# Seven early expert units, denser gate groups, and a second table that is gathered by list from its first unit

## The chip, the core and the metric

One NeuronCore of a Trainium2 chip runs the whole kernel. The metric is the device time of one execution in microseconds (us). The engines are TensorE (PE in the profile, PEld for its weight loads), VectorE (DVE), ScalarE (ACT), GpSimd (POOL) and SyncE (SP). SP, ACT and POOL start DMA transfers here.

## The reference

One layer of a streaming encoder for 256 tokens of width 2048, in float32: an input projection, two kinds of attention, an output projection `w_o`, and then PEER, a layer that picks for each token and each of 8 heads 16 of 16384 experts (128 x 128), each a single neuron.

```python
qr = (hb @ w_pq).reshape(b, t, PEER_HEADS, 2, PEER_DKEY // 2)
sc = jnp.einsum('bthpd,hpnd->bthpn', qr, sub_keys)
s_top, i_top = lax.top_k(sc, PEER_TOPK)
cand = s_top[..., 0, :, None] + s_top[..., 1, None, :]
c_top, c_pos = lax.top_k(cand.reshape(...), PEER_TOPK)
...
expert = i0 * PEER_NKEYS + i1
g = jax.nn.softmax(c_top, axis=-1)
a = gelu(einsum('bthkd,btd->bthk', u_tab[expert], hb))
return einsum('bthk,bthkd->btd', g * a, v_tab[expert])
```

Both tables have 16384 rows of 2048 numbers, 134 MB each.

## The kernel before

The stages follow one another: input projection, attention (to about 345 us), output projection (`tall_unit`, to about 409 us), the query weights `w_pq` (`wide_piece`, to about 510 us), and then PEER in two passes over the tables. The weights come in loads of 512 KB into four buffers `raw`; a load waits until the buffer's last weights have been split (`lo_done`). ScalarE (L570) and VectorE (L877) split them in two parts for TensorE.

**Two ways to an expert.** The last 128 tokens are dense: the *first pass* multiplies them with all of `u_tab`, 128 units of 128 experts (1 MB each, `u_chunk`, 32 matmuls), into scores, ScalarE makes gelu of them (`gelu`), and a *gate* multiplies them by the softmax weights, which are zero where an expert was not picked. Gates come in 32 groups of four tokens (`hots`, `gate_group`, `gate`); group 0 and 1 follow chunks 66 and 67, then one follows every second chunk, the last chunk 126 (`group_chunk`). VectorE's `apply(c)` multiplies a finished chunk from 64 on by its gates. The *second pass* multiplies the gated scores with `v_tab`, unit by unit (`v_chunk`, 8 pieces of 128 x 512). The first 128 tokens go by *rows*: a row is one picked expert for each of 128 tokens, 1 MB, gathered by POOL with an indirect DMA (`gather`), 128 rows of u and 128 of v. VectorE multiplies a u row with the tokens (L1192) and adds up a v row (L1201), in `next_row`. Rows stand in up to eight buffers; a gather waits until its buffer's last row has been used (`row_used`). Rows are used between the steps of VectorE's other work: two after each `top_k`, one beside each gate group, and from then on one after another.

**Units and their places.** Units of u go through a ring of four buffers. SP loads the even ones and ACT the odd ones (`odd_unit`), each when its buffer has been used (`unit_used`). Ahead of that, units 0 to 4 have places of their own (`first_units`) and are loaded among the loads of `w_pq`; units 5 to 8 are loaded into the ring around the end of that stage (L436 to L440). In the second pass the ring has six buffers. Units 0 to 5 of v are loaded in full, by SP and ACT. From unit 6 on, POOL gathers them by a list (L544): ACT sums up the absolute scores of each expert (`units_used`), VectorE turns a sum of zero into a row number beyond the table (`list_units`), and the gather skips such rows. v rows are listed in the same way (`weigh`). POOL's queue holds the gathers of units and rows in one fixed order: first 88 rows (`ROWS_U`), then units with 168 rows spread between 120 units.

**Ones.** The gates for picked experts are taken from a large area set to ones, by one memset of 128 x 8192 on POOL (L536), when five units have been used; the first gate waits for it (`ones_set`).

Of the kernel before, what the change touches and what calls it, by code (L numbers as in the profile page):

```python
# [18 lines left out]
def build_block(nc, io):  # L19
# [49 lines left out]
    NRING, NROW = 4, 8  # L69
# [3 lines left out]
    V_FULL = 6  # L73
# [3 lines left out]
    with ExitStack() as ctx:  # L77
# [49 lines left out]
        def region(at, n):  # L127
            return acts[:, at:at + n]
# [50 lines left out]
        x2n = [region(D * b, D) for b in range(TT)]  # L179
        A_QR = TT * D  # L180
        qr = region(A_QR, 16 * SEQ).rearrange("p (c t) -> p c t", c=16)
# [6 lines left out]
        first_units = [region(2 * UNIT * i, 2 * UNIT) for i in (0, 1, 4, 7, 5)]  # L188
# [59 lines left out]
        unit_in = [sem(f"unit_in{i}") for i in range(V_FULL)]  # L248
        first_in = [sem(f"first_in{i}") for i in range(NRING + 1)]
        value_in = [sem(f"value_in{i}") for i in range(V_FULL)]  # L250
# [125 lines left out]
        def _(sp):  # L376
# [26 lines left out]
            wo = io["w_o"].rearrange("(k p) n -> p k n", p=P)  # L403
            for group in range(2):
# [4 lines left out]
            def u_unit(v):  # L409
                return io["u_tab"][ds(v * P, P), :]  # L410
# [6 lines left out]
            def first_unit(j):  # L417
                sp.dma_start(first_units[j], u_unit(j)).then_inc(first_in[j], 16)

            query_weights(0, 3)  # L420
            sp.wait_ge(piece_used, 2 * B_PQ + 2)
            first_unit(0)
            query_weights(3, 4)
            first_unit(1)
            query_weights(4, 5)
            first_unit(2)
            query_weights(5, 6)
            first_unit(3)
            query_weights(6, 7)
            sp.wait_ge(x2_stored, 16)  # L430
            sp.wait_ge(xT_mm, KD)
            first_unit(4)
            query_weights(7, 8)

            sp.wait_ge(lo_done, 2 * (B_U + 3) - 2 * (NRAW - 1))
            sp.dma_start(ring[1], u_unit(NRING + 1)).then_inc(unit_in[1], 16)  # L436
            sp.wait_ge(piece_used, 2 * B_U)
            for j in range(2, NRING):
# [1281 lines left out]
```

## Time and profile before

| | us |
|---|---|
| median of 3 runs (1521.24 to 1523.47) | 1522.17 |
| the profiled execution | 1521.85 |
| its span, first to last instruction | 1519.8 |
| outside the span | 2.05 |
| TensorE busy | 1451.8 (96%) |
| VectorE busy | 1154.4 (76%) |
| ScalarE busy | 487.8 (32%) |
| GpSimd busy | 430.5 (28%) |

The DMA engines moved 516.25 MB in the span, of which POOL's queue (q0, all gathers) moved 294.93 MB and the queues of SP (q1) and ACT (q10) 220.44 MB. A busy engine is not yet a bound: the table sums over stages with different limits, and busy matmuls may be slowed by a lower clock. The chain of work that ended last is 53% TensorE, 23% waits for DMA and 16% VectorE.

### The profile page before, as it was taken

The page shows a single profiled execution, that of the slowest core. Times are in us where ns is not written, and L with a number is a line of the kernel's source. Part 1 is how long each engine was busy: PE and PEld are TensorE (multiplying, and loading weights), DVE is VectorE, ACT ScalarE, POOL GpSimd, SP SyncE. Part 2 cuts the span into 40 slices and gives each one's busy share as a digit, 9 for nine tenths or more (in the row PEclk, how much of TensorE's full clock was granted, in tenths as well). Part 3 has the DMA queues.
Part 4 walks back from the last instruction along what each step waited for, and adds up shares of the span by engine and source line. Part 5 has one row for each costly group of instructions (what it writes and reads, how often), then busy time and mean ns, then how long its engine had stood idle before and what let it go on. Part 6 is the DMA issues. An engine that isn't in the chain of part 4 may idle for free.

```text
span 1519.8 us, 21779 instructions
## 1 busy us (share of the span) xinstructions
PE 1451.8 (96%) x7977; PEld 1099.0 (72%) x7977; DVE 1154.4 (76%) x1797; ACT 487.8 (32%) x1402; POOL 430.5 (28%) x422
## 2 busy tenths in 40 slices
PE   8999999999999999999989999998897899999998
PEld 6767888888899999999989999983333343444443
DVE  5425688586687799999377777778766899998997
ACT  6646656764655200000134444457000000000000
POOL 2020000000001232222210111126444666665762
PEclk9999999999999999999999999999989999999999
DMA  9764544637669899999999999999999999999997
GB/s 348 277 139 111 163 134 139 206 131 240 205 232 407 335 398 422 421 422 421 422 421 421 422 422 416 403 414 417 419 416 417 404 392 398 398 412 352 382 408 281
DMA packets 115528, 516.25 MB, mean 340 GB/s; under 512 B 26112, under 2 KB 28288, under 8 KB 63312
## 3 DMA queue, kind: packets, MB, share of 16 engines
q0 software_dynamic: 57776, 294.93, 49.0%
q1 hardware_dynamic: 47888, 154.09, 27.9%
q10 hardware_dynamic: 9792, 66.35, 10.6%
q8 instruction: 35, 0.57, 0.2%
q14 instruction: 37, 0.30, 0.1%
HBM read 628.91 MB, written 3.41 MB: 416 GB/s over the span
## 4 chain that ended last, share of the span: by engine, by line
PE 53%; DMA 23%; DVE 16%; issue 4%; POOL 3%; ACT 1%; another core or an unknown queue 0%; POOLq 0%; ACTq 0%; SPq 0%; DVEq 0%
PE ps L1643 12%; PE ps L1597 12%; DMA acts<-in_v_tab,acts 8%; PE ps L1379 6%; PE ps L1384 6%; PE ps L1381 6%; DMA late<-in_u_rows,sel 6%; DVE late L1192 3%; DMA raw<-in_v_tab,acts 3%; DMA late<-in_v_tab,acts 3%; DVE ps L1201 2%; PE ps L1401 2%; PE ps L1543 2%; PE ps L1539 2%; PE ps L1538 2%
## 5 line engine op out<-in xcount | busy, mean ns | idle before, releaser
L877 DVE TENSOR_TENSOR w_lo<-raw,w_hi 128x512 fp32r<-128x512 f32 (+1 forms) x288 | 188.1, 682 | 129.7 <-ACT w_hi L570 127.7
L1597 PE MATMUL ps<-acts,late 128*128 128x128 f32 x1984 | 233.4, 277 | 7.3 <-DMA late<-in_u_tab 6.0
L1597 PEld LDWEIGHTS ps<-acts,late 128*128 128x128 f32 x1984 | 227.6, 193 | 10.8 <-ACT acts L783 5.7
L1597 PE MATMUL ps<-acts,raw 128*128 128x128 f32 x1952 | 228.7, 276 | 5.3 <-DMA raw<-in_u_tab 3.7
L1597 PEld LDWEIGHTS ps<-acts,raw 128*128 128x128 f32 x1952 | 222.1, 192 | 9.0 <-DMA raw<-in_u_tab 4.4
L570 ACT ACTIVATE w_hi<-raw 128x512 fp32r<-128x512 f32 (+1 forms) x288 | 170.2, 622 | 85.3 <-PE ps L1543 40.3
L1643 PE MATMUL ps<-raw,acts 128*128 128x512 f32 x352 | 161.8, 611 | 13.1 <-DMA raw<-in_v_tab,acts 10.7
L1643 PE MATMUL ps<-acts 128*128 128x512 f32 x336 | 156.9, 618 | 16.7 <-DMA acts<-in_v_tab,acts 15.5
L1201 DVE SCALAR_TENSOR_TENSOR ps<-acts,sel,ps 128x2048 f32<-128x2048 f32 x63 | 148.4, 2355 | 16.8 <-DMA acts<-in_v_tab,acts 9.4
L1201 DVE SCALAR_TENSOR_TENSOR ps<-late,sel,ps 128x2048 f32<-128x2048 f32 x63 | 148.4, 2355 | 15.2 <-DMA late<-in_v_tab,acts 7.9
L1643 PE MATMUL ps<-late,acts 128*128 128x512 f32 x336 | 150.3, 597 | 9.8 <-DMA late<-in_v_tab,acts 8.5
L1379 PE MATMUL ps<-w_hi,hT_hi 128*128 128x512 f32 (+1 forms) x448 | 148.9, 413 | 3.9 <-DVE hT_lo L890 3.2
L525 POOL DMA_INDIRECT acts<-in_u_rows,sel x62 | 72.8, 1174 | 265.7 <-DVE acts L1192 213.4
L525 POOL DMA_INDIRECT late<-in_u_rows,sel x66 | 79.2, 1199 | 238.5 <-DVE late L1192 218.4
L1643 PEld LDWEIGHTS ps<-raw,acts 128*128 128x128 f32 x352 | 67.4, 195 | 104.3 <-issue 83.1
L1643 PEld LDWEIGHTS ps<-acts 128*128 128x128 f32 x336 | 64.8, 197 | 106.0 <-issue 78.3
L1384 PE MATMUL ps<-w_lo,hT_hi 128*128 128x512 f32 (+1 forms) x448 | 137.5, 388 | 0.6 <-DVE w_lo L877 0.6
L1381 PE MATMUL ps<-w_hi,hT_lo 128*128 128x512 f32 (+1 forms) x448 | 137.7, 389 | 0.0
L1643 PEld LDWEIGHTS ps<-late,acts 128*128 128x128 f32 x336 | 62.3, 190 | 95.6 <-issue 74.3
L1192 DVE SCALAR_TENSOR_TENSOR late<-late,acts 128x2048 f32<-128x2048 f32 x43 | 97.7, 2287 | 26.8 <-DMA late<-in_u_rows,sel 26.6
L1379 PEld LDWEIGHTS ps<-w_hi,hT_hi 128*128 128x128 f32 x448 | 80.8, 190 | 25.2 <-issue 6.8
L1384 PEld LDWEIGHTS ps<-w_lo,hT_hi 128*128 128x128 f32 x448 | 84.2, 188 | 18.2 <-DVE w_lo L877 1.1
(225 smaller groups left out, 1958.0 us busy)
## 6 DMA issues: line engine op xcount, KB each, us to landing
raw<-in_w_in SPq DMA_DIRECT2D x72, 512.0 KB, 4.2
late<-in_u_tab SPq DMA_DIRECT2D x32, 1024.0 KB
raw<-in_u_tab SPq DMA_DIRECT2D x31, 1024.0 KB
raw<-in_u_tab ACTq DMA_DIRECT2D x30, 1024.0 KB
late<-in_u_tab ACTq DMA_DIRECT2D x30, 1024.0 KB
raw<-in_w_o SPq DMA_DIRECT2D x32, 512.0 KB, 4.3
raw<-in_w_pq SPq DMA_DIRECT2D x32, 512.0 KB, 4.7
acts<-in_u_tab SPq DMA_DIRECT2D x5, 1024.0 KB, 8.8
```

The source lines that it names most:

```text
L525: pool.indirect_dma_start(row[BUF[r]], None, io["u_rows"], bass.IndirectOffsetOnAxis(ap=idx[:, n:n + 1], axis=0)).then_inc(row_in[BUF[r]], 16)
L570: nc.scalar.activation(whi[(2 * j + half) % NPART][:, 0:w], raw[j % NRAW][:, half * w:half * w + w], ACT.Copy).then_inc(hi_done, 1)
L877: V.tensor_tensor(wlo[slot_no][:, 0:w], raw[j % NRAW][:, half * w:half * w + w], whi[slot_no][:, 0:w].bitcast(F32), ALU.subtract).then_inc ...
L1192: V.scalar_tensor_tensor(row[BUF[r]], row[BUF[r]], 1.0, held if moved else hs, ALU.mult, ALU.mult, accum_out=a_sel[:, n:n + 1]).then_inc(r ...
L1201: V.scalar_tensor_tensor(held, row[BUF[r]], w_sp[:, n:n + 1], acc if r == V_ROW[0] else held, ALU.mult, ALU.add).then_inc(row_used, 1)
L1379: mm(out[b], hT_hi[:, k, t[b]], whi[part][:, 0:w], start=start and kk == 0, stop=False)
L1381: mm(out[b], hT_lo[:, k, t[b]], whi[part][:, 0:w], start=False, stop=False)
L1384: ins = mm(out[b], hT_hi[:, k, t[b]], wlo[part][:, 0:w], start=False, stop=stop and kk == 1)
L1401: ins = mm(ps[:, bank, :], src[:, k, b * P:b * P + P], w[:, k, :], start=k == 0, stop=k == ks - 1)
L1538: mm(out, whi[piece % NPART][:, w], hT_hi[:, k, :], start=k == 0, stop=False)
L1597: ins = mm(ps[:, q, 0:N_DN], unit[:, k * P:k * P + P], hF[:, k, :], start=k == 0, stop=k == KD - 1)
L1643: ins = mm(out_bank(n), acts_c[i * V_FULL + q], ring[q][:, 512 * n:512 * n + 512], start=first, stop=last)
```

## The change

- Units 0 to 6 of u have places of their own. Units 0 to 4 are loaded among the second half of the `w_o` loads, the first behind a wait for the attention's last matmuls (`y_mm`); 5 and 6 among those of `w_pq`. Units 8 and 9 go into the ring late in that stage, then 7 and 10. The query results `qr` move to four small buffers in turn, with a wait of ACT for `score_mm`.
- The ones are set in four parts behind row 25 of POOL's order, with two gathers between them.
- From group 2 on there are five gate groups in nine chunks; the last group follows chunk 121.
- ACT sums up units 0 to 5 of v at chunk 123, VectorE lists them at chunk 124, and POOL gathers them like all others.
- Each of the last five chunks (123 to 127) is followed by a row product, so that 83 rows have been used at the end of the first pass in place of 81. Still 88 rows are gathered ahead. Later there are 164 rows for 123 units, and the last two rows are gathered behind the last unit.

```diff
+        qr = [early[:, 256:512], early[:, 1024:1280], early[:, 1408:1664], gate_low[:, 0:SEQ]]
-        first_units = [region(2 * UNIT * i, 2 * UNIT) for i in (0, 1, 4, 7, 5)]
+        first_units = [region(2 * UNIT * i, 2 * UNIT) for i in (0, 1, 2, 3, 4, 7, 5)]
-        ROWS_SB = 81
+        ROWS_SB = 83
-        UNIT_GROUPS = [(V_FULL, 22), (22, 64), (64, NKEY)]
+        UNIT_GROUPS = [(0, V_RING), (V_RING, 22), (22, 64), (64, NKEY)]
...
-            return FIRST_G + 2 * g
+            return FIRST_G + 4 + 9 * ((g - 2) // 5) + 2 * ((g - 2) % 5)
+        GROUP_AT = {group_chunk(g): g for g in range(N_GRP)}
+        LISTED_AT = group_chunk(N_GRP - 1) + 2
...
             for group in range(2):
-                with sp.Fori(0, D // 512) as n:
+                if group:
+                    sp.wait_ge(y_mm, 16)
+                    first_unit(0)
+                for n in range(D // 512):
                     for j in range(4):
                         k = 8 * group + 2 * j
-                        load(n * 4 + (B_WO + 16 * group + j), j, wo[:, k:k + 2, ds(n * 512, 512)])
+                        load(n * 4 + (B_WO + 16 * group + j), j, wo[:, k:k + 2, n * 512:n * 512 + 512])
+                    if group:
+                        first_unit(1 + n)
...
+            query_weights(0, 2)
+            first_unit(5)
+            query_weights(2, 6)
             sp.wait_ge(x2_stored, 16)
             sp.wait_ge(xT_mm, KD)
+            first_unit(6)
+            query_weights(6, 8)
+            for j in range(2):
+                sp.wait_ge(lo_done, 2 * (B_U + 2 * j + 1) - 2 * (NRAW - 1))
+                sp.dma_start(ring[j], u_unit(2 * NRING + j)).then_inc(unit_in[j], 16)
             sp.wait_ge(piece_used, 2 * B_U)
+            sp.dma_start(ring[3], u_unit(N_FIRST)).then_inc(unit_in[3], 16)
             sp.dma_start(ring[2], u_unit(2 * NRING + 2)).then_inc(unit_in[2], 16)
...
-            gathers(0, R_FRONT + 6)
-            pool.wait_ge(unit_used, NRING + 1)
-            pool.memset(region(A_ONES, NKEY * N_DN - A_ONES), 1.0).then_inc(ones_set, 1)
-            gathers(R_FRONT + 6, ROWS_U)
+            gathers(0, R_FRONT + 18)
+            pool.wait_ge(unit_used, N_FIRST)
+            for n in range(4):
+                part = (NKEY * N_DN - A_ONES) // 4
+                pool.memset(region(A_ONES + part * n, part), 1.0).then_inc(ones_set, 1)
+                gathers(R_FRONT + 18 + 2 * n, R_FRONT + 20 + 2 * n)
+            gathers(R_FRONT + 26, ROWS_U)
             done = ROWS_U
-            for u in range(V_FULL, NKEY):
+            for u in range(NKEY):
                 for k, (first, end) in enumerate(UNIT_GROUPS):
                     if u == first:
                         pool.wait_ge(unit_ready, k + 1)
+                if u < NRING:
+                    pool.wait_ge(unit_used, NKEY + u + 1 - NRING)
+                elif u == NRING:
+                    pool.wait_ge(unit_used, NKEY)
+                elif u == NRING + 1:
+                    pool.wait_ge(hs_moved, 4)
+                    pool.wait_ge(row_used, ROWS_SB)
+                else:
+                    pool.wait_ge(unit_used, NKEY + u + 1 - V_RING)
...
-                end = ROWS_U + (len(ROWS) - ROWS_U) * (u + 1 - V_FULL) // (NKEY - 2 - V_FULL)
+                end = ROWS_U + max(u - 1, 0) if u < V_RING else ROWS_U + V_RING - 2 + (len(ROWS) - ROWS_U - V_RING + 2) * (u + 1 - V_RING) // (NKEY + 1 - V_RING)
...
+                if c == LISTED_AT:
+                    act.wait_ge(gated, N_GRP)
+                    units_used(*UNIT_GROUPS[0])
...
             for c in range(FIRST_G + 4, NKEY):
+                if c in GROUP_AT and GROUP_AT[c] + 1 < N_GRP:
+                    hots(GROUP_AT[c] + 1)
+                apply(c - 1)
+                if c - 1 in GROUP_AT and GROUP_AT[c - 1] >= 2:
                     next_row()
                     gate(g)
                     g += 1
+                if c == LISTED_AT + 1:
+                    list_units(0)
+                if c >= LISTED_AT:
+                    next_row()
```

Three places show what moves. **SP's queue from `w_o` to the start of the first pass**, `raw<-in_w_o` and `raw<-in_w_pq` being the loads of weights, `in_u_tab` the units. Before (the `w_o` loop, units among the `w_pq` loads, ring loads at the end):

```order
L383 DMA raw<-in_w_o 128x2x512
...
L418 DMA acts<-in_u_tab 128x2048 [waits piece_used]
...
L383 DMA raw<-in_w_pq 128x1024 [waits lo_done] x4
...
L418 DMA acts<-in_u_tab 128x2048
...
L383 DMA raw<-in_w_pq 128x1024 [waits lo_done] x4
...
L436 DMA raw<-in_u_tab 128x2048 [waits lo_done]
L439 DMA late<-in_u_tab 128x2048 [waits piece_used]
L440 DMA raw<-in_u_tab 128x2048
L442 DMA late<-in_u_tab 128x2048 [waits unit_used]
```

With the change:

```order
L386 DMA raw<-in_w_o 128x2x512 [waits lo_done] x16
L412 DMA acts<-in_u_tab 128x2048 [waits y_mm]
L386 DMA raw<-in_w_o 128x2x512 [waits lo_done] x4
L412 DMA acts<-in_u_tab 128x2048
L386 DMA raw<-in_w_o 128x2x512 [waits lo_done] x4
...
L412 DMA acts<-in_u_tab 128x2048
...
L440 DMA raw<-in_u_tab 128x2048 [waits lo_done] x2
L442 DMA late<-in_u_tab 128x2048 [waits piece_used]
L443 DMA late<-in_u_tab 128x2048
```

The unit loads move from the `w_pq` loads to the `w_o` loads, and two of the ring loads wait for the split of weights only.

**VectorE's queue at the end of the first pass**, L1278 and L1283 being the last gate, L1288 and L1293 `apply`, L1192 and L1197 row products. Before:

```order
L1278 TENSOR_TENSOR acts<-acts,gate_low 128x4x128 [waits dve_chain]
L1288 TENSOR_TENSOR acts<-acts,early 128x128 [waits gated,gelu_done]
L1192 SCALAR_TENSOR_TENSOR acts,sel<-acts 128x2048 [waits row_in6]
L1192 SCALAR_TENSOR_TENSOR acts,sel<-acts 128x2048 [waits row_in7]
L1192 SCALAR_TENSOR_TENSOR late,sel<-late,acts 128x2048 [waits row_in4]
L1217 TENSOR_SCALAR acts<-acts 128x16 [waits used_done,expert_in]
L1218 TENSOR_TENSOR acts<-acts 128x16 [waits dve_chain]
```

With the change:

```order
L1283 TENSOR_TENSOR acts<-acts,gate_low 128x4x128 [waits dve_chain]
L1293 TENSOR_TENSOR acts<-acts,early 128x128 [waits gated,gelu_done]
L1197 SCALAR_TENSOR_TENSOR acts,sel<-acts 128x2048 [waits row_in6]
L1293 TENSOR_TENSOR acts<-acts,early 128x128 [waits gated,gelu_done]
L1222 TENSOR_SCALAR acts<-acts 128x6 [waits used_done,expert_in]
L1223 TENSOR_TENSOR acts<-acts 128x6 [waits dve_chain]
L1197 SCALAR_TENSOR_TENSOR acts,sel<-acts 128x2048 [waits row_in7]
L1293 TENSOR_TENSOR acts<-acts,early 128x128 [waits gated,gelu_done]
L1197 SCALAR_TENSOR_TENSOR late,sel<-late,acts 128x2048 [waits row_in4]
```

The row products, which stood together behind the last `apply`, stand one behind each, and a list of six units stands between them.

**POOL's queue at the turn of the passes**, L525 and L516 being row gathers, L544 and L546 unit gathers. Before:

```order
L525 DMA acts<-in_u_rows,sel 128x2048 [waits row_used] x2
L544 DMA raw<-in_v_tab,acts 128x2048 [waits unit_used,unit_ready]
L525 DMA late<-in_u_rows,sel 128x2048 [waits row_used]
L544 DMA raw<-in_v_tab,acts 128x2048 [waits unit_used]
L525 DMA late<-in_u_rows,sel 128x2048 [waits row_used]
L544 DMA late<-in_v_tab,acts 128x2048 [waits unit_used]
L525 DMA acts<-in_u_rows,sel 128x2048 [waits row_used] x2
L544 DMA late<-in_v_tab,acts 128x2048 [waits unit_used]
```

With the change:

```order
L516 DMA acts<-in_u_rows,sel 128x2048 [waits row_used] x2
L546 DMA raw<-in_v_tab,acts 128x2048 [waits unit_used,unit_ready]
L546 DMA raw<-in_v_tab,acts 128x2048 [waits unit_used]
L546 DMA late<-in_v_tab,acts 128x2048 [waits unit_used]
L516 DMA late<-in_u_rows,sel 128x2048 [waits row_used]
L546 DMA late<-in_v_tab,acts 128x2048 [waits unit_used]
L516 DMA late<-in_u_rows,sel 128x2048 [waits row_used]
L546 DMA acts<-in_v_tab,acts 128x2048 [waits unit_used]
L516 DMA acts<-in_u_rows,sel 128x2048 [waits row_used]
L546 DMA acts<-in_v_tab,acts 128x2048 [waits row_used,hs_moved]
```

Units 0 to 5 come first now, behind the same 88 row gathers, the first of them with a wait for its list (`unit_ready`).

## Rows read from the trace of the kernel before

**Rows 1.** The page, the span in 40 slices of 38 us: DMA busy tenths, GB/s

```profile
DMA  9764544637669899999999999999999999999997
GB/s 348 277 139 111 163 134 139 206 131 240 205 232 407 335 398 422 421 422 421 422 421 421 422 422 416 403 414 417 419 416 417 404 392 398 398 412 352 382 408 281
```

**Rows 2.** Stretches: length, busy us (xinstructions) of PE, PEld, DVE, ACT, POOL, PEclk, DMA share, GB/s

```profile
360.00:410.00 50.00, 49.93 (x236) 41.71 (x236) 33.52 (x55) 30.34 (x61) 0.00 (x0) 1.00 0.60 199
530.00:540.00 10.00, 10.00 (x92) 10.00 (x91) 9.65 (x17) 0.83 (x3) 7.45 (x3) 1.00 0.89 332
540.00:770.00 230.00, 218.48 (x1885) 212.92 (x1883) 193.71 (x542) 19.09 (x61) 60.19 (x38) 1.00 1.01 422
770.00:1010.00 240.00, 232.88 (x2033) 231.11 (x2034) 182.92 (x258) 116.00 (x347) 31.59 (x32) 0.99 1.01 416
1060.00:1210.00 150.00, 125.54 (x262) 51.39 (x262) 109.11 (x99) 1.44 (x9) 77.85 (x79) 0.93 1.02 414
1210.00:1360.00 150.00, 145.93 (x336) 62.48 (x335) 137.44 (x59) 0.00 (x0) 99.20 (x102) 1.00 1.01 399
```

**Rows 3.** Waits of PE from 1016 to 1520: total us, times, longest

```profile
PE ps L1643 <- DMA acts<-in_v_tab,acts: 15.5, 10, 3.2
PE ps L1643 <- DMA raw<-in_v_tab,acts: 10.7, 7, 2.7
PE ps L1643 <- DMA late<-in_v_tab,acts: 8.5, 7, 2.2
```

**Rows 4.** Timeline of ACT about 359: start, us, what, [idle before <-releaser]

```profile
359.39 1.15 ACT L570 ACTIVATE w_hi<-raw 128x512 fp32r<-128x512 f32 x2 [4.46 <-DMA raw<-in_w_o]
```

**Rows 5.** Timeline of SP's queue, 495 to 545

```profile
508.84 1.02 SPq L439 DMA_DIRECT2D late<-in_u_tab  x2
535.75 0.33 SPq L442 DMA_DIRECT2D late<-in_u_tab  x1
```

**Rows 6.** Timeline of DVE, 505 to 560

```profile
519.88 2.29 DVE L1192 SCALAR_TENSOR_TENSOR late<-late,acts 128x2048 f32<-128x2048 f32 x1 [5.01 <-DMA late<-in_u_rows,sel]
524.85 2.29 DVE L1192 SCALAR_TENSOR_TENSOR late<-late,acts 128x2048 f32<-128x2048 f32 x1 [2.67 <-DMA late<-in_u_rows,sel]
530.26 5.34 DVE L1157 CAST acts<-acts 128x32 f32<-128x32 uint32 x1
540.98 2.28 DVE L1192 SCALAR_TENSOR_TENSOR late<-late,acts 128x2048 f32<-128x2048 f32 x1
554.48 2.29 DVE L1192 SCALAR_TENSOR_TENSOR acts<-acts 128x2048 f32<-128x2048 f32 x1
```

**Rows 7.** Timeline of POOL, the memset of the ones

```profile
528.64 6.93 POOL L536 MEMSET acts<- 128x8192 f32 x1 [12.20 <-PE ps L1597]
```

**Rows 8.** Timeline of PE, the first gate group

```profile
774.53 1.22 PE L1613 MATMUL ps<-hot_a 128*128 128x256 f32 x4 [6.00 <-ACT hot_a L795]
```

**Rows 9.** Groups of DVE from 770 to 1010: the gate products

```profile
L1278 DVE TENSOR_TENSOR acts<-acts,gate_low 128x512 f32<-128x512 f32 x31 | 40.8, 1316 | 1.1
```

**Rows 10.** Timeline of PE, the first five chunks of the first pass

```profile
510.28 18.30 PE L1597 MATMUL ps<-acts 128*128 128x128 f32 x160
```

**Rows 11.** Queue of POOL's gathers (packets, MB, share) in 1060:1210, its row gathers, then 1210:1360

```profile
q0 software_dynamic: 11903, 61.56, 100.6%
...
late<-in_u_rows,sel POOLq DMA_INDIRECT x14
acts<-in_u_rows,sel POOLq DMA_INDIRECT x14
...
q0 software_dynamic: 14332, 59.34, 99.6%
```

**Rows 12.** Timeline of DVE, the first of the output's additions

```profile
1513.98 1.48 DVE L1350 TENSOR_TENSOR acts<-ps,acts 128x512 f32<-128x512 f32 x2 [2.53 <-PE ps L1643]
```

**Rows 13.** Timeline of POOL at the turn of the passes

```profile
1014.61 0.94 POOL L525 DMA_INDIRECT late<-in_u_rows,sel  x1 [6.69 <-DVE late L1192]
1019.14 2.75 POOL L525 DMA_INDIRECT acts<-in_u_rows,sel  x1 [3.59 <-DVE acts L1192]
```

More of the change, by code:

```diff
@@ L814, in odd_unit, with units_used @@
                 act.wait_ge(unit_used, c + 1 - NRING)
-                src = io["u_tab"] if c < NKEY else io["v_tab"]
-                act.dma_start(ring[c % NRING], src[c % NKEY * P:c % NKEY * P + P, :]).then_inc(unit_in[c % NRING], 16)
+                act.dma_start(ring[c % NRING], io["u_tab"][c * P:c * P + P, :]).then_inc(unit_in[c % NRING], 16)
+            def units_used(first, end):
+                for u in range(first, end):
+                    if u >= 12:
+                        act.wait_ge(used_done, u - 11)
+                    at = P * (u % 12)
+                    nc.scalar.activation(early[:, at:at + P], acts_c[u], ACT.Abs, accum_out=used_sum[:, u:u + 1]).then_inc(used_done, 1)
             for c in range(NKEY):
                 gelu(c)
-                if c % 2 and c > 3:
+                if c % 2 and N_FIRST <= c < NKEY - NRING:
                     odd_unit(c + NRING)
@@ L831, in _ @@
                         row_gelu(h)
-            def units_used(first, end):
-                for u in range(first, end):
-                    if u >= V_FULL + 12:
-                        act.wait_ge(used_done, u - V_FULL - 11)
-                    at = P * (u % 12)
-                    nc.scalar.activation(early[:, at:at + P], acts_c[u], ACT.Abs, accum_out=used_sum[:, u:u + 1]).then_inc(used_done, 1)
+                if c == LISTED_AT:
+                    act.wait_ge(gated, N_GRP)
+                    units_used(*UNIT_GROUPS[0])
             act.wait_ge(gelu_done, NKEY)
@@ L844, in _ @@
             act.wait_ge(applied, NKEY - FIRST_G)
-            act.wait_ge(gated, N_GRP)
-            for first, end in UNIT_GROUPS:
+            for first, end in UNIT_GROUPS[1:]:
                 units_used(first, end)
@@ L1558, in head_scores @@
                         c = 2 * hp + i
-                        ins = mm(ps[:, 2 + g % 4, i * P:i * P + P], qr[:, c, b * P:b * P + P], subk[:, c, :], start=True, stop=True)
+                        ins = mm(ps[:, 2 + g % 4, i * P:i * P + P], qr[c % 4][:, b * P:b * P + P], subk[:, c, :], start=True, stop=True)
                     ins.then_inc(score_mm, 1)
@@ L1623, in _ @@
             slot_transposes()
-            for q in range(4):
-                u_chunk(FG, q)
-                if q >= 2:
-                    gate_group(q - 2, q - 2, True)
-            with pe.Fori(FG + 1, NKEY // 4) as i:
-                for q in range(4):
-                    u_chunk(i, q)
-                    if q % 2 == 0:
-                        gate_group(i * 2 + (q // 2 - 2 * FG), q // 2, False)
+            for c in range(FIRST_G, NKEY):
+                u_chunk(c // NRING, c % NRING)
+                if c in GROUP_AT:
+                    gate_group(GROUP_AT[c], GROUP_AT[c] % 2, GROUP_AT[c] < 2)
             pe.wait_ge(gated, N_GRP)
             def v_chunk(i, q, first=False, last=False):
-                if isinstance(i, int) and i == 0:
-                    pe.wait_ge(unit_in[q], 16 * (NKEY // NRING - (q == 0)) if q < NRING else 16)
-                else:
-                    pe.wait_ge(value_in[q], i * 16)
+                pe.wait_ge(value_in[q], i * 16 + 16)
                 for n in range(KD // 4):
-                    ins = mm(out_bank(n), acts_c[i * V_FULL + q], ring[q][:, 512 * n:512 * n + 512], start=first, stop=last)
+                    ins = mm(out_bank(n), acts_c[i * V_RING + q], ring[q][:, 512 * n:512 * n + 512], start=first, stop=last)
                     if last:
```

95 lines of the change are left out of this document (30 added, 65 removed).

## The prediction

> **What bounds the kernel now.** I read the page first, the engine list and the 40 slices, then a table of stretches, then the waits in single stretches.
>
> In the long stretches TensorE is nearly always busy, 218 of 230 us from 540 to 770 [rows 2], which looks like a kernel bound by its matmuls. The slices say otherwise [rows 1]: from the fourteenth on, about a third of the way in, the DMA engines are full in nearly every slice, at some 420 GB/s for a third of the span. The stretches put times to it [rows 2]. From 540 to 770 us the DMA share is 1.01 at 422 GB/s, from 770 to 1010 it is 1.01 at 416, from 1060 to 1210 it is 1.02 at 414. Only from 1210 on does the rate fall to 399 while TensorE is busy 146 of 150 us: there the backlog is gone. Ahead of 540 there is room: 199 GB/s in 360 to 410, 332 in 530 to 540.
>
> Where does TensorE pay for the full DMA? Little in the first pass, but in the second: its matmuls wait 34.7 us for units of the second table, in three groups of waits [rows 3], and between 1060 and 1210 TensorE is busy for only 125.5 of 150 us [rows 2]. So from 540 to about 1210 bytes are time. A transfer that is moved to before 540, or that is not made, shortens the end by its size over 421 GB/s, 2.5 us for a unit or row of 1.0486 MB, as long as those waits of 34.7 us last. A wait inside that stretch, with the DMA full beside it, costs nothing by itself: the units go on coming in and a later wait gets shorter. I make the sum in these terms.
>
> **The change part by part.**
>
> *Units 0 to 4 among the loads of w_o.* Five loads of 1.05 MB go onto SP's queue, the first behind a wait for the attention's last matmuls. They take 5.24 MB / 421 = 12.5 us of the DMA in some 50 us in which it is 0.60 full [rows 2], so there is room. The danger is one place: the w_o load that ScalarE waits for at 359.39 (idle 4.46 us [rows 4]) is already late, and TensorE has little left in hand there. The first early unit stands behind sixteen loads of w_o, so it is issued about then and can share the DMA with one late load; a whole unit ahead of it would be 2.5 us. Everything behind moves with it. I take **+1** (0 to +3).
>
> *Seven early units, two more ring loads before the pass, and the memset.* Before, units 6 and 7 go out only at 508.84, unit 8 right behind, just where the pass starts and rows are needed [rows 5]. VectorE then waits 5.01 and 2.67 us for rows [rows 6], and its conversion at 530.26 takes 5.34 us while GpSimd clears 128x8192 elements in 6.93 us from 528.64 [rows 7]. These are 13.0 us in which VectorE uses no row. After, units 6, 8 and 9 have landed by then or nearly, and the memset comes in four parts of 6.93/4 = 1.73 us, each of which may stop VectorE for half its length on average, 3.5 us in all. So VectorE runs some 9.5 us ahead. It uses two rows each 13.5 us there (540.98 and 554.48 start two pairs [rows 6]), so about 9.5/13.5 x 2 = 1.4 rows, 1.48 MB, come in before 540 that came after: 3.5 us. The units themselves give little: the ring has four places, and unit 11 can't be loaded before unit 7 is used, after eight chunks, about where it is loaded now. Unit 10, which now goes out at 535.75 [rows 5] and is half in by 540 at that rate, will be all in: 1.2 us. Together **-5**, rounded. With no lead kept it is about -1. With VectorE ahead by the whole 13.0 us (4.8 us of rows) and two units ahead (5.0 us) it is -9.8. The wait of 6.00 us of TensorE for the first gate group [rows 8] should go too, but by the rule above it is not a second gain.
>
> *Gate groups at 5 in 9 chunks in place of 1 in 2.* The same 32 groups in fewer chunks; each group brings one row product. Now a group comes each 240/31 = 7.74 us from 770 to 1010 [rows 9] with two units and a row, 3.15 MB, which asks for 406 GB/s. A chunk without a group takes 18.30/5 = 3.66 us [rows 10], so a group adds 0.42. Nine units and five rows will be 14.68 MB in 9 x 3.66 + 5 x 0.42 = 35.0 us: 419 GB/s, just what the DMA gives. I take **0** (-2, since the DMA moves only 416 GB/s there now, to +3).
>
> *The first six units of the second table by list.* They were read in full. How much of a listed unit is read? From 1210 to 1360 GpSimd issues 102 gathers [rows 2], all of them by list, and its queue moves 59.34 MB [rows 11] of the 107.0 that 102 full ones would be: 0.55. From 1060 to 1210 it is 79 gathers [rows 2], 28 of them full rows of the first table (14 in each of two groups [rows 11]), and 61.56 MB: (61.56 - 29.36) / 53.48 = 0.60. With 0.58 the six save 6 x 0.42 x 1.0486 = 2.64 MB, at 421 GB/s **-6.3**. Units and rows can't be told apart well in these sums. If units are read to 0.67 and rows to 0.47 (which meets both stretches) it is -4.9, if to 0.45, -8.2.
>
> The rate at which a saved byte is counted is what a rule would change. The Trainium skill, page "DMA: Bandwidth & Descriptors", section "Specifications", gives an HBM limit of about 358 GB/s for a core, and by that the same bytes would be worth 7.4 us. The 422 GB/s over 230 us [rows 2] is above this limit, so the measured rate decides.
>
> *Their list and their place in the queue.* ScalarE's six sums and VectorE's two small operations at chunk 124 are below 1 us and lie beside chunks of 3.66. But the gathers now stand on GpSimd's queue behind rows up to the 88th, where SP and ScalarE issued the loads before. Unit 0 may land late; with the DMA full meanwhile, that costs only what is left idle: **+0.5** (0 to +4, one chunk).
>
> *Five row products behind the last chunks, and the tail.* VectorE does rows 78 to 82 while TensorE does chunks 123 to 127. There are two rows more in the pass, and after that 1.33 rows for each unit in place of 1.4. The last two rows are now gathered behind the last unit. Now VectorE waits 2.53 us for TensorE in the end [rows 12], which is about what two issues of GpSimd cost. **+0.5** (-1 to +3).
>
> *Sum:* 1 - 5 + 0 - 6.3 + 0.5 + 0.5 = -9.3 us. The profiled execution took 1521.85 (0.3 below the median of the runs), so **1512.5 us**.
>
> **The rivals.**
>
> *B, the early lead is worth nothing.* The ring is full at 515 us and the DMA then idles until unit 7 is used; VectorE's rows are limited by buffers anyway. Then the second term is 0: 1 - 6.3 + 1 = -4.3, **1517.5 us**. For it speaks that unit 11 goes out no earlier; against it that VectorE's 13.0 us are lost to things that the change takes away.
>
> *E, both gains at their upper ends.* -9.8 and -8.2 with no costs: -18, **1504 us**.
>
> *C, slower: GpSimd can't issue fast enough at the turn of the passes.* Issues take 0.94 us, as at 1014.61, but 2.75 us at 1019.14 [rows 13], where VectorE does row products one after the other. The change puts row products into the last five chunks and six more gathers on GpSimd just there. If the six units and the six rows among them each took 2.75 + 0.30 us, that is 36.6 us for 6 x 0.61 + 6 x 1.05 = 9.9 MB, which the DMA moves in 23.6: 13 us idle, **1525.5 us**. It decides from 1.97 us a gather on. Against it: the 2.75 us is one issue, and rows gathered ahead keep the DMA busy for a while.
>
> The Trainium skill, page "SBUF — State Buffer", section "SBUF: two separate sides", has a rule that speaks for C and against the change: while VectorE holds the port that it shares with GpSimd, GpSimd can't write its descriptors, and loads from SP or ScalarE don't suffer. The issue of 2.75 us agrees with it; that all twelve would meet it, nothing here shows.
>
> *N, no change.* The first six units are nearly all used, so that the list saves under 3 us, or a w_o load is held back by 3 us and the lead is lost: about **1521 us**.
>
> **How the numbers follow.** The forecast 0.46, B 0.18, E 0.12, N 0.12, C 0.12. Differences below 0.2% (3 us) can't be told from none. Forecast, B and E are faster: 0.76; N is the same: 0.12; C is slower: 0.12. The range leaves out most of C and the far end of E: 1503 to 1520.5, which takes in B with its w_o term at its upper end.
>
> **What would show it.** Right: in the changed profile VectorE has no waits of 5.01 and 2.67 us at 515 to 525 and no conversion above 2 us; the wait of TensorE for the first gate group is below 2 us; GpSimd's queue moves some 3.6 MB more and the two hardware queues 6.3 MB less; TensorE's waits for units of the second table fall from 34.7 to 24 to 27 us. Wrong: w_o's end moved by over 2 us; the rate from 770 to 1010 below 410 GB/s with waits of TensorE on units; a stretch around the turn (1000 to 1030) with a DMA share below 0.9, or gathers of 2.75 us in a row there, which would be C; waits for the second table still at 30 us or more, which would be B or N.

## The result and the profile after

The changed kernel takes 1510.28 us (median of 4 runs, 1509.02 to 1510.55); the kernel before took 1521.97 beside it. The ratio is 0.9925, with a 95% interval of 0.9913 to 0.9937, so the change gains 9.6 to 13.2 us. The forecast was 1512.5 us. The profiled execution took 1510.55 us, 11.3 less than that of before, its span 1508.8.

First the page of the changed kernel, the same two lines of its 40 slices as [rows 1], the sum of all DMA packets, and its queues:

```profile
DMA  9864544648769899999999999999999999999996
GB/s 358 272 131 117 166 128 140 207 128 292 275 211 338 346 369 419 422 421 422 421 421 420 420 421 420 421 406 409 418 416 417 407 387 392 397 410 380 395 401 261
DMA packets 115544, 513.13 MB, mean 340 GB/s; under 512 B 26524, under 2 KB 28700, under 8 KB 63724
...
q0 software_dynamic: 58640, 297.85, 49.8%
q1 hardware_dynamic: 47456, 150.94, 28.0%
q10 hardware_dynamic: 9360, 63.20, 10.1%
```

The total falls from 516.25 to 513.13 MB. GpSimd's queue q0 moves 2.92 MB more, the other two 6.30 MB less (from 220.44): the six units went from one side to the other, and 3.38 MB of them are not read any more, so that 0.46 of their rows are left. The remaining 0.26 MB are loads of instructions (queues q8 and q14), which grew from 0.87 to 1.13 MB.

The stretches, to be held against [rows 2] (same columns), with two new ones at the turn of the passes, from 1010 and from 1020 us:

```profile
360.00:410.00 50.00, 48.64 (x222) 39.91 (x221) 31.91 (x52) 29.32 (x57) 0.00 (x0) 1.00 0.84 297
530.00:540.00 10.00, 10.00 (x92) 10.00 (x91) 9.69 (x22) 0.83 (x3) 1.61 (x1) 1.00 0.74 306
540.00:770.00 230.00, 221.27 (x1913) 216.17 (x1912) 194.70 (x542) 22.97 (x74) 67.52 (x42) 1.00 1.01 418
770.00:1010.00 240.00, 232.52 (x2021) 228.32 (x2020) 190.28 (x263) 113.87 (x352) 37.32 (x36) 1.00 1.01 420
1010.00:1020.00 10.00, 6.04 (x51) 5.64 (x50) 3.45 (x6) 4.78 (x21) 7.64 (x6) 1.00 0.92 360
1020.00:1030.00 10.00, 10.00 (x21) 4.27 (x20) 7.16 (x10) 10.00 (x70) 5.66 (x7) 0.83 1.01 397
1060.00:1210.00 150.00, 128.28 (x277) 52.51 (x276) 109.72 (x94) 0.43 (x2) 79.42 (x81) 0.97 1.02 414
1210.00:1360.00 150.00, 147.87 (x343) 64.52 (x342) 134.47 (x58) 0.00 (x0) 98.44 (x100) 1.00 1.01 396
```

The loads in the `w_o` stage are there (297 GB/s for 199). From 530 to 540 the DMA has less to do than before (306 for 332). From 770 to 1010 the DMA now moves 420 GB/s for 416. TensorE is busy 128.3 of 150 us from 1060 on, for 125.5. The new hole is at the turn of the passes: a share of 0.92 and 360 GB/s, where the kernel before had 1.01 and 424. Behind TensorE's wait for unit 0 there (below) its mean granted clock is 0.83 from 1020 to 1030, a mix of its two levels, 1.2 and 2.4 GHz.

The single places, to be held against [rows 6], [rows 7] and [rows 8]: VectorE's rows and conversion at the start of the first pass, one of GpSimd's four memsets, TensorE at the first gate group.

```profile
521.53 2.29 DVE L1197 SCALAR_TENSOR_TENSOR late<-late,acts 128x2048 f32<-128x2048 f32 x1 [3.63 <-DMA late<-in_u_rows,sel]
...
524.01 2.29 DVE L1197 SCALAR_TENSOR_TENSOR late<-late,acts 128x2048 f32<-128x2048 f32 x1 [0.18 <-DMA late<-in_u_rows,sel]
...
529.43 0.18 DVE L1162 CAST acts<-acts 128x32 f32<-128x32 uint32 x1
...
535.32 2.29 DVE L1197 SCALAR_TENSOR_TENSOR late<-late,acts 128x2048 f32<-128x2048 f32 x1
...
596.95 0.79 DVE L1162 CAST acts<-acts 128x32 f32<-128x32 uint32 x1
```

```profile
595.88 1.82 POOL L529 MEMSET acts<- 128x2048 f32 x1
```

```profile
768.33 0.74 PE L1619 MATMUL ps<-hot_a 128*128 128x256 f32 x4 [0.93 <-ACT hot_a L799]
```

The two waits for rows are 3.63 and 0.18 us, where they were 5.01 and 2.67. The conversion takes 0.18 us, and 0.79 beside a memset, where it took 5.34. The pair of rows that started at 540.98 starts at 535.32. TensorE waits 0.93 us for the first gate group in place of 6.00, and comes to it 6.2 us sooner.

TensorE's waits for units of the second table, as in [rows 3]:

```profile
PE ps L1641 <- DMA raw<-in_v_tab,acts: 17.9, 13, 4.0
PE ps L1641 <- DMA late<-in_v_tab,acts: 9.6, 8, 1.9
PE ps L1641 <- DMA acts<-in_v_tab,acts: 1.3, 2, 0.7
```

They sum to 28.8 us, 5.9 less than before, though the kernel is 11 us faster. One of them is new, 4.0 us for unit 0 (TensorE starts the second pass at 1019.39 and not at 1016.32). So the sum of these waits doesn't account for the gain. TensorE's path as a whole doesn't either. From its first to its last matmul of the second pass TensorE now takes 478.5 us and took 500.2; 13.8 of the 21.7 us are idle time inside the pass and 7.9 are busy time, at a mean granted clock of 0.99 for 0.98. But the pass starts 3.1 us later, and VectorE, which waited for TensorE in the end [rows 12], now ends 5 us behind it. No run separates a price of the clock from that of late units; where the clock was lowest for long, 0.93 from 1060 to 1210 in the kernel before, the DMA was full.

Bytes do account for it. What the DMA had moved from the start to 1210 us, the kernel before first, then the change:

```profile
DMA packets 86206, 399.05 MB, mean 330 GB/s; under 512 B 12045, under 2 KB 14221, under 8 KB 47965
```

```profile
DMA packets 87237, 400.30 MB, mean 331 GB/s; under 512 B 12938, under 2 KB 15114, under 8 KB 48858
```

By 1210 us the change is 1.25 MB ahead, and it has 3.12 MB less to move in all: 112.83 MB are left against 117.20, or 4.37 MB less. The kernel before needed 309.8 us for its 117.20 MB (1519.8 - 1210), 2.64 us each; 4.37 x 2.64 = 11.5 us, where the spans differ by 11.0. The same count at earlier times tells where the lead comes from: +2.11 MB by 540 us (121.14 against 119.03), +1.20 by 770 (217.23 against 216.03), +2.17 by 1010 (318.08 against 315.91), +1.29 by 1030 (325.64 against 324.35).

### The profile page after: what moved, and what is told of

Same layout as the page of the kernel before. It is cut to its first block, busy times and chain, and to the rows that moved or that the text cites. A ratio compares the mean times of both kernels' runs of the same rounds, so it can differ in the third digit from the quotient of the medians.

```text
span 1508.8 us, 21667 instructions
## 1 busy us (share of the span) xinstructions
PE 1446.1 (96%) x7977; PEld 1098.6 (73%) x7977; DVE 1150.2 (76%) x1799; ACT 487.0 (32%) x1414; POOL 440.5 (29%) x431
## 2 busy tenths in 40 slices
DMA packets 115544, 513.13 MB, mean 340 GB/s; under 512 B 26524, under 2 KB 28700, under 8 KB 63724
## 4 chain that ended last, share of the span: by engine, by line
PE 51%; DMA 26%; DVE 17%; issue 3%; POOL 2%; ACT 1%; DVEq 0%; POOLq 0%; ACTq 0%; SPq 0%
PE ps L1641 13%; PE ps L1603 9%; DMA raw<-in_v_tab,acts 8%; PE ps L1385 6%; PE ps L1390 6%; PE ps L1387 6%; DMA late<-in_u_tab 4%; DMA late<-in_v_tab,acts 3%; DMA late<-in_u_rows,sel 3%; DVE late L1197 3%; DMA raw<-in_u_tab 2%; PE ps L1407 2%; PE ps L1549 2%; PE ps L1545 2%; PE ps L1544 2%
## 5 line engine op out<-in xcount | busy, mean ns | idle before, releaser
L1603 PE MATMUL ps<-acts,late 128*128 128x128 f32 x1952 | 228.4, 276 | 9.1 <-DMA late<-in_u_tab 7.1
L1603 PEld LDWEIGHTS ps<-acts,late 128*128 128x128 f32 x1952 | 221.9, 192 | 13.8 <-issue 5.9
L1603 PE MATMUL ps<-acts,raw 128*128 128x128 f32 x1920 | 224.3, 276 | 6.2 <-DMA raw<-in_u_tab 4.7
L1603 PEld LDWEIGHTS ps<-acts,raw 128*128 128x128 f32 x1920 | 218.0, 192 | 10.5 <-ACT early L787 5.4
L1641 PE MATMUL ps<-acts 128*128 128x512 f32 x336 | 148.3, 594 | 1.3 <-DMA acts<-in_v_tab,acts 1.3
L516 POOL DMA_INDIRECT late<-in_u_rows,sel x66 | 82.2, 1246 | 229.5 <-DVE late L1197 206.0
L516 POOL DMA_INDIRECT acts<-in_u_rows,sel x62 | 72.0, 1162 | 258.7 <-DVE acts L1197 206.8
L1197 DVE SCALAR_TENSOR_TENSOR late<-late,acts 128x2048 f32<-128x2048 f32 x44 | 99.9, 2287 | 22.1 <-DMA late<-in_u_rows,sel 22.0
L1197 DVE SCALAR_TENSOR_TENSOR acts<-acts 128x2048 f32<-128x2048 f32 x39 | 88.8, 2286 | 12.6 <-DMA acts<-in_u_rows,sel 12.5
## 6 DMA issues: line engine op xcount, KB each, us to landing
late<-in_u_tab ACTq DMA_DIRECT2D x30, 1024.0 KB, 11.3
```

The costliest lines, as they stand in the source:

```text
L516: pool.indirect_dma_start(row[BUF[r]], None, io["u_rows"], bass.IndirectOffsetOnAxis(ap=idx[:, n:n + 1], axis=0)).then_inc(row_in[BUF[r]], 16)
L1197: V.scalar_tensor_tensor(row[BUF[r]], row[BUF[r]], 1.0, held if moved else hs, ALU.mult, ALU.mult, accum_out=a_sel[:, n:n + 1]).then_inc(r ...
L1603: ins = mm(ps[:, q, 0:N_DN], unit[:, k * P:k * P + P], hF[:, k, :], start=k == 0, stop=k == KD - 1)
L1641: ins = mm(out_bank(n), acts_c[i * V_RING + q], ring[q][:, 512 * n:512 * n + 512], start=first, stop=last)
```

## The experiments

The theory under test: from 540 us on the DMA is the bound, and an edit is worth the bytes that it saves or moves into an idle DMA, whatever TensorE waits for. The rival: what counts are the waits on TensorE's path. Each kernel was timed beside the kernel before, which took 1521.0 to 1521.1 us each time. The change itself was timed again in the same way:

> The changed kernel itself on this chip, for the others of this call: 1509 to 1511.

Measured: 1509.28 us (ratio to before 0.9921, 0.9908 to 0.9935). Differences in time to the change below are from this time. This profile had moved 400.66 MB by 1210 us where the first had moved 400.30: two executions of one kernel differ by 0.36 MB, about 1 us.

**The six units in full again** (`odd_unit` and `v_unit` as before, list and gathers from unit 6 on).

```diff
-        UNIT_GROUPS = [(0, V_RING), (V_RING, 22), (22, 64), (64, NKEY)]
+        UNIT_GROUPS = [(V_RING, 22), (22, 64), (64, NKEY)]
...
-                if c == LISTED_AT + 1:
-                    list_units(0)
...
```

> The changed kernel with units 0 to 5 of the second table loaded in full by SP and ScalarE again; all else stays. Theory of bytes (from 540 us on the DMA is full, so a byte costs 1/421 us per kB): 3.1 MB more are 7.4 us, less about 2.2 us for the dip in the DMA at the turn of the passes that goes: 1514.5 to 1518. Rival (waits of TensorE are the price): the wait of 3.96 us for unit 0 and the lowered clock behind it go, the saved bytes are hidden: 1505 to 1510.

Measured: 1518.69 us (0.9988, 0.9979 to 0.9997), 9.4 more than the change. The wait for unit 0 fell to 0.76 us, the dip at the turn was gone (419 GB/s from 1010 to 1020), and by 1210 us it was even 1.06 MB ahead of the change's first profile. Still it loses, since 3.36 MB more are to be moved. The rival falls: the wait for unit 0 went, and the time grew. Other waits came in its place: TensorE's waits for units of the second table sum to 35.6 us here, and its mean granted clock from 1010 to 1060 is 0.93 for 0.97. The size is a little above what was expected.

**The unit loads where they were before.**

```diff
-                if group:
-                    sp.wait_ge(y_mm, 16)
-                    first_unit(0)
...
+            query_weights(0, 3)
+            sp.wait_ge(piece_used, 2 * B_PQ + 2)
+            first_unit(0)
+            query_weights(3, 4)
+            first_unit(1)
...
+            first_unit(5)
+            sp.wait_ge(piece_used, 2 * B_U)
+            first_unit(6)
...
```

> The changed kernel with the unit loads ahead of the first pass at the places where they stood before (none among the w_o loads, unit 5 and the ring's late). Theory of bytes: the lead of 2.1 MB at 540 us shrinks to the rows that the split memset brings (0.7 MB), the start of the pass comes 1.8 us earlier: 1512.5 to 1514. Rival (the ring's four places give the lead back, only the cost at w_o counts): 1508 to 1510.3.

Measured: 1512.98 us (0.9955, 0.9941 to 0.9968), 3.7 more. This is the time that the theory gave, but not by the way it gave it: at 540 us this kernel was 0.76 MB behind, at 600 us it was level (145.65 MB against 145.56), and the loss, 0.9 MB, came at the turn of the passes, where the DMA fell to 334 and 342 GB/s. So the ring does give the lead at 540 back at once, as rival B of the prediction said. Why the turn is worse is not shown. At 1000 us both kernels had moved 313.90 MB, but here the last chunks and the gather of unit 0 came 1.9 us later (1009.93 for 1008.03); 1.9 us of a full DMA are 0.8 MB, nearly the whole loss.

**One memset of all ones.**

```diff
-            gathers(0, R_FRONT + 18)
+            gathers(0, R_FRONT + 6)
             pool.wait_ge(unit_used, N_FIRST)
-            for n in range(4):
-                part = (NKEY * N_DN - A_ONES) // 4
...
+            pool.memset(region(A_ONES, NKEY * N_DN - A_ONES), 1.0).then_inc(ones_set, 4)
+            gathers(R_FRONT + 6, ROWS_U)
```

> The changed kernel with one memset of all ones ahead of rows 14 and 15, when seven units have been used. Theory of bytes: VectorE's chain falls back by 4.5 to 5.5 us, that is 0.7 row or 0.7 MB: +1.7 us, 1511.5 to 1513. Rival 1 (VectorE's chain sets the first gate and so the end): +4.5 us, 1514.5 or more. Rival 2 (hidden): 1510.3.

Measured: 1519.12 us (0.9987, 0.9978 to 0.9996), 9.8 more, the first rival's direction and twice its price. GpSimd's timeline shows why:

```profile
515.82 0.93 POOL L516 DMA_INDIRECT acts<-in_u_rows,sel  x1 [0.30 <-issue]
535.93 6.93 POOL L527 MEMSET acts<- 128x8192 f32 x1 [19.18 <-PE ps L1600]
543.00 0.94 POOL L516 DMA_INDIRECT late<-in_u_rows,sel  x1
```

GpSimd stands 19.18 us at the memset's wait for seven units, with rows behind it whose buffers are free, and sets ones for 6.93 us more. The DMA moves 282 GB/s from 510 to 540 us against 351, 2.1 MB less; from 530 to 540 it moves only 38 GB/s. VectorE falls back by only 3.0 us (a pair of rows at 551.80 for 548.82). Another 0.9 MB are lost at the turn, and by 1210 us it is 3.19 MB behind, 8.5 us at 2.65. Seven early units make the memset's wait longer, so the early units and the memset's new place only work together.

**Only the four memsets at their new place, in the kernel before.**

```diff
-            gathers(0, R_FRONT + 6)
+            gathers(0, R_FRONT + 18)
             pool.wait_ge(unit_used, NRING + 1)
-            pool.memset(region(A_ONES, NKEY * N_DN - A_ONES), 1.0).then_inc(ones_set, 1)
+            for n in range(4):
+                part = (NKEY * N_DN - A_ONES) // 4
...
```

> The kernel before with one part of the change: the ones in four memsets behind row 25, nothing else. Theory of bytes: rows 14 and 15 go out before 530 us and not at 536, the DMA is filled from 530 to 540 (0.9 MB, at the 0.39 MB per us of the second pass 2.3 us): 1518 to 1520, TensorE's wait of 6.00 us for the first gate below 2 us. Rival (that wait is the gain, or VectorE's 13 us): 1515 or less.

Measured: 1519.01 us (0.9989, 0.9980 to 0.9998), 2.0 less than before. The time is as the theory had it; the stretch 530 to 540 now moves 424 GB/s, and the kernel is 1.09 MB ahead of the one before at 540 us, 0.98 at 770 and 2.24 at 1010. TensorE's wait for the first gate group was still 3.64 us, not below 2.

**The five row products behind the last chunk.**

```diff
-                if c >= LISTED_AT:
-                    next_row()
```

> The changed kernel with the five row products behind the last chunk's product in a run, not one behind each of the last five chunks. Theory that gathers are stretched by row products at the turn (2.94, 2.17 and 2.90 us in place of 1.0): the gathers of units 0 to 2 come out sooner, the DMA's dip of 0.92 MB from 1010 to 1020 goes, 1507.5 to 1509.5. Rival (five products of 2.29 us later, so unit 5 and the next rows come later): 1512 to 1518.

Measured: 1524.52 us (1.0024, 1.0015 to 1.0033), 15.2 more than the change and slower than before. My theory of the stretched gathers was wrong in sign, and the rival's size was too small. Its stretches and GpSimd's timeline at the turn:

```profile
1000.00:1010.00 10.00, 9.16 (x83) 9.00 (x82) 0.88 (x3) 0.94 (x4) 0.00 (x0) 1.00 0.57 235
1010.00:1020.00 10.00, 2.82 (x26) 2.63 (x24) 6.83 (x6) 7.11 (x38) 3.76 (x2) 0.74 0.07 16
```

```profile
992.54 0.93 POOL L516 DMA_INDIRECT late<-in_u_rows,sel  x1 [8.05 <-DVE late L1197]
1015.94 2.74 POOL L516 DMA_INDIRECT acts<-in_u_rows,sel  x1 [22.47 <-DVE acts L1197]
1018.99 1.91 POOL L516 DMA_INDIRECT acts<-in_u_rows,sel  x1 [0.30 <-issue]
1021.20 1.98 POOL L546 DMA_INDIRECT raw<-in_v_tab,acts  x1 [0.30 <-issue]
```

GpSimd waits 22.47 us for a buffer that only a row product behind the last chunk frees. Unit 0 stands behind that gather, TensorE waits 15.36 us for it, and from 1010 to 1020 the DMA moves 16 GB/s.

**The same with 84 rows ahead,** so that no gather ahead of unit 0 needs a late product.

```diff
-        ROWS_U = 88
+        ROWS_U = 84
```

> The kernel with the five row products behind the last chunk (14 us slower than the change) once more, with 84 rows and not 88 gathered ahead, so that no gather ahead of unit 0 waits for one of those five products; 172 rows for 123 units behind. Theory (GpSimd stood at such a gather, unit 0 behind it, and the DMA ran dry): most of the 14 us come back, 1510 to 1514. Rival (the late products themselves cost it): 1519 or more.

Measured: 1522.77 us (1.0007, 0.9998 to 1.0016), only 1.8 back, a time in the rival's range. Unit 0 came in time (TensorE starts the second pass at 1014.27 without a wait), and the kernel was nearly as slow: with four rows fewer GpSimd has no row left to gather and waits 25.81 us for TensorE to free unit 0's buffer, and the DMA has little to do, 146 GB/s from 1005 to 1010 and 179 from 1010 to 1015. The queue that stood still was one way for the DMA to run dry, and freeing it was another.

**84 rows ahead in the changed kernel.** The clearest case of waits against bytes (the same one line, with the products among the last chunks).

> The changed kernel with 84 rows gathered ahead and not 88 (172 rows for 123 units behind, a pace like that of the run with rows sooner). Theory of bytes: unit 0 lands sooner, the same bytes have to be moved: 1508.5 to 1511. Rival (the wait of 3.96 us for unit 0 and the lower clock behind it are on the path): 1504 to 1506.5.

Measured: 1519.66 us (0.9987, 0.9978 to 0.9996), 10.4 more. Neither number was right. TensorE at the turn, and the stretches from 1000 on:

```profile
1014.58 7.03 PE L1641 MATMUL ps<-raw,acts 128*128 128x512 f32 x16
1021.45 3.60 PE L1641 MATMUL ps<-late,acts 128*128 128x512 f32 x8
1025.92 3.70 PE L1641 MATMUL ps<-late,acts 128*128 128x512 f32 x8 [0.87 <-DMA late<-in_v_tab,acts]
```

```profile
1000.00:1010.00 10.00, 9.78 (x87) 9.81 (x88) 7.14 (x10) 2.38 (x15) 4.44 (x2) 1.00 0.60 216
1010.00:1020.00 10.00, 10.00 (x56) 7.06 (x55) 3.24 (x6) 5.46 (x25) 8.12 (x6) 1.00 0.60 190
```

TensorE has no wait for unit 0, starts the second pass 4.2 us sooner than the change beside it (1018.80), and the kernel ends 10 us later. The DMA was 0.60 full for 20 us. By 1210 us it had moved:

```profile
DMA packets 86296, 396.11 MB, mean 327 GB/s; under 512 B 12508, under 2 KB 14684, under 8 KB 48428
```

That is 4.55 MB less than the change when timed again (400.66), 12 us at 2.65; the spans differ by 11.5. GpSimd waits 25.38 us for TensorE here, too. I had expected "the same bytes" and not asked whether the DMA would have work at the turn: the rows ahead are this work.

**Only the denser gate groups, in the kernel before** (`group_chunk` and `GROUP_AT` of the change, with the loops of TensorE and VectorE that use them).

```diff
-            return FIRST_G + 2 * g
+            return FIRST_G + 4 + 9 * ((g - 2) // 5) + 2 * ((g - 2) % 5)
```

> The kernel before with one part of the change: five gate groups in nine chunks, nothing else. Theory of bytes: the DMA moves 403 GB/s from 950 to 1000 us, where the rows' buffers are full; denser rows fill it, some 1 MB by the end of the pass, -2 us: 1518.5 to 1520.5. Rival (no row is gathered sooner): 1521 to 1522. Rival (420 GB/s asked for, TensorE waits): 1523 or more.

Measured: 1522.38 us (1.0015, 1.0006 to 1.0024), 1.4 more than before. The first half came as expected: 0.74 MB ahead at 1010 us. Then it was lost again. The last group follows chunk 121, no row is used from there to the end of the pass, GpSimd waits 22.47 us for a row's buffer once more, and from 1010 to 1030 the DMA moves 350 GB/s where it moved 422. The time lies just above the first rival's range, but not for its reason. So the denser gates by themselves cost time. They let the list be made in time, and they need the five row products.

**The first unit a step later among the w_o loads.**

```diff
-                if group:
-                    sp.wait_ge(y_mm, 16)
-                    first_unit(0)
...
                     if group:
-                        first_unit(1 + n)
+                        if n == 0:
+                            sp.wait_ge(y_mm, 16)
+                        first_unit(n)
...
```

> The changed kernel with the first unit behind the first four of the second half's w_o loads, not ahead of them (units 1 to 3 behind the next ones, unit 4 among the w_pq loads). Theory of bytes: the pass starts 1.4 to 1.8 us earlier and moves the same bytes: 1509.5 to 1511. Rival (TensorE's 1.36 us there are on the path to the end): 1508 to 1509.

Measured: 1508.54 us (0.9924, 0.9911 to 0.9938). TensorE has no wait left in the stage (90.0 of 90 us busy from 330 to 420, against 88.6 in the change), and the ratio is the change's 0.9921 to 0.9925. In microseconds the time lies in the rival's range, but 0.7 us less than the change is within the noise. The cost at `w_o` is real in the trace and can't be seen in the time.

**The rows spread over 120 units,** so that the last ones are gathered ahead of the last units.

```diff
-                end = ... * (u + 1 - V_RING) // (NKEY + 1 - V_RING)
+                end = ... * (u + 1 - V_RING) // (NKEY - 2 - V_RING)
```

> The changed kernel with 164 rows spread over 120 units and not 123, so that the last rows are gathered ahead of the last units as before. Theory: in the changed kernel VectorE ends 5 us behind TensorE (1502.9 against 1497.8), and both would end together: -2 to -3 us, 1507 to 1508.5. Rival (the DMA ends at the same time and the rows only push the units): 1510 to 1511.

Measured: 1508.47 us (0.9927, 0.9913 to 0.9940). The change ended with VectorE 5 us behind TensorE, and this kernel with VectorE waiting 1.33 us for TensorE, at the same time by the ratio. What one engine gains in the end the other loses, as the last rows and the last units share the DMA. The number lies at the edge of what was expected, but the change itself came out 1 us lower, too, when timed again: the theory's gain of 2 to 3 us isn't there.

**Both of the last two,** with the rows over 121 units:

> The changed kernel with the unit loads a step later among the w_o loads, and 164 rows over 121 units: VectorE's rows and TensorE end within 2 us of one another. Theory (only the tail after the last transfer is left to gain): 1507.5 to 1509. Rival (nothing): as the change on this chip.

Measured: 1510.23 us (0.9923, 0.9909 to 0.9936), runs from 1506.92 to 1510.34. Its profiled execution was the shortest of all (span 1505.1), but no version that is certainly faster than the change was found.

**All kernels by one count.** MB left at 1210 us, the span, and 1210 + 2.65 us for each MB left (2.65 is 1508.3 - 1210 over the 112.47 MB left of the change when timed again):

| kernel | left | span | by the count |
|---|---|---|---|
| before | 117.20 | 1519.8 | 1520.6 |
| the change | 112.83 | 1508.8 | 1509.0 |
| six units in full | 115.13 | 1516.5 | 1515.1 |
| unit loads as before | 113.81 | 1511.2 | 1511.6 |
| one memset | 116.02 | 1517.2 | 1517.5 |
| rows behind | 117.29 | 1520.4 | 1520.8 |
| rows behind, 84 ahead | 117.65 | 1521.5 | 1521.8 |
| 84 ahead | 117.02 | 1519.8 | 1520.1 |
| before, four memsets | 115.67 | 1517.0 | 1516.5 |
| before, dense gates | 118.22 | 1521.4 | 1523.3 |
| a step later | 111.90 | 1506.6 | 1506.5 |
| rows sooner | 112.21 | 1506.4 | 1507.4 |
| two together | 112.01 | 1505.1 | 1506.8 |

All lie within 2 us, over a range of 16 us. The count doesn't say why bytes are late; the single runs above do, as far as they go.

## Why the prediction was right

The time lies in the range, 2.2 us from the forecast, and the mechanism held: a full DMA, paid for by bytes. That the sum came so near is in part luck: the list gave more than its term, the early units' lead did not last, the turn cost more, and these errors cancel. Point by point:

- *What bounds the kernel* was right but for one sentence, "Only from 1210 on does the rate fall to 399 while TensorE is busy 146 of 150 us: there the backlog is gone." It isn't. The DMA share is 1.01 from 1210 to 1360 in both kernels ([rows 2] has it), and the bytes left at 1210 give the end of all of them. The lower rate goes with gathers that skip rows. So a MB is worth 2.65 us and not 2.38. TensorE is nearly full there as well, 147.9 of 150 us, and no run tells how much of the 2.65 is its share.
- *The list,* forecast -6.3, is the term that was sized too small: 3.38 MB of the six units were not read and not 2.64, near the prediction's other bound of 0.45. Net of the instructions the kernel moves 3.12 MB less, and each was worth more, 8.3 us. Undone, it cost 9.4.
- *Units and memset,* forecast -5: the lead at 540 us was 2.11 MB, 5.6 us at 2.65, but 0.9 MB of it were gone by 770. What the memsets gave stayed (alone in the kernel before 1.09 MB at 540 us and 0.98 at 770); what the early units gave went at once (0.76 MB at 540 us, nothing at 600). So rival B was right for the units and wrong for the memsets. VectorE came 5.7 us ahead, not 9.5: shorter waits for rows gave 3.9 us and the conversion 4.8, but VectorE came to these waits 3.0 us later than before. The memset's price was put down to VectorE; the larger part is the gathers that stand behind the memset's wait on GpSimd. The four parts cost VectorE 0.3 us each (its lead falls from 5.7 us ahead of them to 4.5 behind them), not half their length.
- *Denser gates,* forecast 0: +1.4 us alone. The changed kernel gains 1.0 MB on the one before from 770 to 1010, but this can't be put down to them: the four memsets alone gain 1.26 MB there, the denser gates alone 0.62.
- *Place in the queue,* forecast +0.5: unit 0 came 4.0 us late as the upper end said, and 0.9 MB were lost at the turn, 2.3 us. Rival C's mechanism was there (gathers of 2.94, 2.17 and 2.90 us), over three gathers and not twelve.
- *The row products,* forecast +0.5, were taken for a small cost. They are a condition: without them the change is slower than before by 3.4 us. Rival C looked for the slow side in GpSimd's issue rate; the real one was a gather that waits for a late product with the second table's units behind it.
- *`w_o`,* forecast +1, and *the tail:* no effect on the time that can be told from none. In the trace the first pass does start 1.8 us later (512.10 for the 510.28 of [rows 10]).

Of the signs named, the wait of the first gate group, the conversion, the bytes of the two hardware queues (just -6.3) and the rate from 770 to 1010 came as said. GpSimd's queue moved 2.92 MB more and not 3.6, since more rows are skipped. The waits for the second table did not come as said: 28.8 us, above 24 to 27, of which 4.0 are for unit 0. When timed again they were 30.8 us, and 30 was named as a sign of rival B or of no change; by the byte count this sum was no good sign. The rows' waits became shorter and did not vanish.

The four parts undone one at a time cost 9.4, 3.7, 9.8 and 15.2 us, 38 together, for a change that gains 11.8. As far as the runs show, they don't add up because they hold one another up: the list needs the early last gate group, that needs row products for the DMA to have work, and the early units need the memset's later place.

## What to carry to other kernels

Where the DMA is full over several stages, count the bytes moved by some late time and what is left; a wait of the busiest engine that the count doesn't confirm is no loss, and one that goes away may hide an idle DMA. Look at the turns between stages first: there a queue in fixed order, whose next transfer waits for a buffer that only later work frees, leaves the DMA dry with ready transfers behind it. When parts of a change enable each other, the sum of their single prices says little; ask for each what it needs.

## What the runs showed of the hardware

A gather on GpSimd that starts beside a row product of VectorE whose two large operands lie in SBUF ends some 0.8 to 0.9 us after it, as if it began only then. All 20 gathers that start beside such a product in the changed kernel do so. At the turn of the passes:

```profile
1009.35 2.17 POOL L546 DMA_INDIRECT raw<-in_v_tab,acts  x1 [0.30 <-issue]
1012.66 2.90 POOL L546 DMA_INDIRECT late<-in_v_tab,acts  x1 [1.14 <-PE ps L1603]
```

```profile
1008.36 2.29 DVE L1197 SCALAR_TENSOR_TENSOR late<-late,acts 128x2048 f32<-128x2048 f32 x1
...
1012.41 2.29 DVE L1197 SCALAR_TENSOR_TENSOR acts<-acts 128x2048 f32<-128x2048 f32 x1
```

The products end at 1010.65 and 1014.70, the gathers at 1011.52 and 1015.56. In the second pass, where the product adds into PSUM and one of its large operands lies there, gathers take 0.99 us beside it. The Trainium skill, page "SBUF — State Buffer", section "SBUF: two separate sides", says that a VectorE operation with two inputs in SBUF takes the port pair that it shares with GpSimd, against a GpSimd operation that reads SBUF, and that the one that comes second is blocked until the first has ended. The 2.17 and 2.90 us agree with it; these gathers read their row numbers from SBUF.

Where all gathers skip rows, the DMA is full at a lower rate: a share of 1.01 at 396 GB/s from 1210 to 1360 in the changed kernel, against 418 to 420 for full units and rows from 540 to 1010. So skipped rows seem to cost DMA time; no run varies their number alone.
